# Modulation chunks of a stretch summed in one held PSUM bank and turned once, in a 16-expert two-block kernel

## The edit

The first four chunks stay as they were (`front_chunk`). The other 32 form five groups of 4 or 8 chunks. A group holds one bank for its whole stretch, the last of `to_act` for a group of 4, the last of `to_dve` for a group of 8, and that rotation goes on with three banks. Chunk n multiplies with a window of `cond_apart`, zero but for the condition at column 7 (others at 15 and 23), so that its result lands in row n of each 32-row group, and it adds to the bank. After the last chunk ScalarE copies the bank once, TensorE turns it once, VectorE sums and adds the bias once. Each half of a chunk now frees its own ring slot.

```diff
+GROUPS_OF_MODS = [(0, 4, 8), (1, 0, 4), (1, 4, 8), (2, 0, 4), (2, 4, 8)]
+SHARED = 8
 class Banks:
+    def following(self):
+        b = self.turns[-1] + 1 if self.turns else 0
+        return b if b < self.open else 0
+    def hold(self, pe):
+        self.open = len(self.banks) - 1
+        self.free(pe, self.open)
+        return self.banks[self.open]
...
-        cond_two = sb("cond_two", [P, KT, 2, 16])
+        cond_apart = sb("cond_apart", [P, KT, SHARED - 1 + 32])
...
+            def mod_chunk(which, i):
+                layer, first_chunk, n_chunks = GROUPS_OF_MODS[group[0]]
+                n = nth[0]
+                if n == 0:
+                    holder[:] = (to_act if n_chunks == 4 else to_dve), None
+                    holder[1] = holder[0].hold(pe)
+                for half in range(2):
+                    w = weights("mod", 4)
+                    for j in range(4):
+                        lhs = cond_apart[:, 4 * half + j, SHARED - 1 - n:SHARED - 1 - n + 32]
+                        ins = pe.matmul(holder[1][32 * j:32 * j + 32, :], lhs, w[:, j, :], start=n == half == 0,
+                                        stop=half == 1 and n == n_chunks - 1, skip_group_check=True)
+                    ins.then_inc(sem("mod_used"), 1)
+                    free_slot(sem("mod_used"), c(sem("mod_used")))
+                nth[0] += 1
+
+            def mods_turned():
+                group[0] += 1
+                nth[0] = 0
+                pe.wait_ge(sem("mods_copied"), group[0])
+                holder[0].release()
+                ps = to_dve.fill(pe)
+                for m in range(4):
+                    ins = pe.transpose(ps[:, m * P:(m + 1) * P], mod_row[:, (group[0] - 1) % 2, m * P:(m + 1) * P], ident)
+                close(to_dve, ins)
...
             mod_chunk(*WITH_GLA_IN[1])
             in_linear(to_act, gla_parts)
-            mod_turn(5)
...
-            for i, chunk in enumerate(BEFORE_GLA_OUT[1:]):
+            for chunk in BEFORE_GLA_OUT[1:]:
                 mod_chunk(*chunk)
-                mod_turn(8 + i)
-            mod_turn(11)
+            mods_turned()
...
-                mod_turn(mod0)
-                mod_turn(mod0 + 1)
                 mod_chunk(*WITH_ROUTER[layer][2])
                 mod_chunk(*WITH_ROUTER[layer][3])
-                mod_turn(mod0 + 2)
-                mod_turn(mod0 + 3)
+                mods_turned()
...
-                        mod_turn(28 + 2 * hd + d - 1)
...
+            def take_mods():            # ScalarE
+                act.wait_ge(sem("dve_tile_ready"), marks["mod_turned", 2 + n])
+                act.wait_ge(sem("mod_used"), marks["mods_summed", n + 1])
+                bank = banks[3 if GROUPS_OF_MODS[n][2] == 4 else 7]
+                act.activation(mod_row[:, n % 2, :], bank[:, :], ACT.Identity).then_inc(sem("mods_copied"), 1)
...
+            def take_mods():            # VectorE
+                which, i, n = GROUPS_OF_MODS[groups_taken[0]]
+                ps = take()
+                parts_of = ps.rearrange("p (m j r) -> p r m j", m=4, j=4)
+                if which == 2:
+                    v(dve.tensor_reduce(into(2), parts_of[:, SHARED:SHARED + n], AX, add))
+                    took(dve.tensor_reduce(into(3), parts_of[:, 2 * SHARED:2 * SHARED + n], AX, add))
+                else:
+                    took(dve.tensor_reduce(into(which), parts_of[:, 0:n], AX, add))
```

More of the change, by code:

```diff
@@ L202, with __init__, free, release @@
 class Banks:
-    def __init__(self, banks, ready, taken):
+    def __init__(self, banks, ready, taken, turns):
         self.banks, self.ready, self.taken, self.n = banks, ready, taken, 0
+        self.turns, self.open = turns, len(banks)
+    def following(self):
+        b = self.turns[-1] + 1 if self.turns else 0
+        return b if b < self.open else 0
+    def free(self, pe, b):
+        filled = [n for n, at in enumerate(self.turns) if at == b]
+        if filled:
+            pe.wait_ge(self.taken, filled[-1] + 1)
+    def hold(self, pe):
+        self.open = len(self.banks) - 1
+        self.free(pe, self.open)
+        return self.banks[self.open]
+    def release(self):
+        self.open = len(self.banks)
     def fill(self, pe, ahead=0):
         n = self.n + ahead
-        if n >= len(self.banks):
-            pe.wait_ge(self.taken, n - len(self.banks) + 1)
-        return self.banks[n % len(self.banks)]
+        if n == len(self.turns):
+            b = self.following()
+            self.free(pe, b)
+            self.turns.append(b)
+        return self.banks[self.turns[n]]
     def read(self, eng):
         eng.wait_ge(self.ready, self.n + 1)
-        return self.banks[self.n % len(self.banks)]
+        return self.banks[self.turns[self.n]]
     def step(self):
@@ L417, in unit_view @@
             return unit_bank(n, kind, b).rearrange("p (a n) -> p a n", a=2)
+        act_turns, dve_turns = [], []
         def act_banks():
-            return Banks(banks[:4], sem("act_tile_ready"), sem("act_tile_taken"))
+            return Banks(banks[:4], sem("act_tile_ready"), sem("act_tile_taken"), act_turns)
         def dve_banks():
-            return Banks(banks[4:], sem("dve_tile_ready"), sem("dve_tile_taken"))
+            return Banks(banks[4:], sem("dve_tile_ready"), sem("dve_tile_taken"), dve_turns)
         rows_from = ROOM - 1024 - ROW_TILES * P
@@ L807, in _, with front_chunk @@
             mods_done = [0]
-            def mod_chunk(which, i, between=None):
+            def front_chunk(which, i, between=None):
                 ps = to_act.fill(pe)
@@ L817, in mod_chunk @@
                         k = 4 * half + j
-                        lhs = (cond_two[:, k].rearrange("p v r -> p (v r)") if which == 2
-                               else cond[:, k:k + 1].to_broadcast([P, 32]))
-                        ins = pe.matmul(ps[32 * j:32 * j + 32, :], lhs, w[:, j, :], start=half == 0, stop=half == 1)
+                        ins = pe.matmul(ps[32 * j:32 * j + 32, :], cond[:, k:k + 1].to_broadcast([P, 32]), w[:, j, :],
+                                        start=half == 0, stop=half == 1)
                 close(to_act, ins)
@@ L825, in mod_chunk @@
                 mods_done[0] += 1
+            group, nth, holder = [0], [0], [None, None]
+            def mod_chunk(which, i):
+                layer, first_chunk, n_chunks = GROUPS_OF_MODS[group[0]]
+                n = nth[0]
+                assert (which, i) == (layer, first_chunk + n)
+                if n == 0:
[11 more added lines that the diff above has]
+            def mods_turned():
+                assert nth[0] == GROUPS_OF_MODS[group[0]][2]
+                group[0] += 1
[6 more added lines that the diff above has]
+                close(to_dve, ins)
+                marks["mod_turned", 3 + group[0]] = to_dve.n
+                marks["mods_summed", group[0]] = c.now(sem("mod_used"))
             def mod_turn(n):
@@ L841, in x_turned @@
                 input_turned(x_in, "x_turned")
-            mod_chunk(0, FRONT[0], between=x_turned)
-            mod_chunk(0, FRONT[1])
+            front_chunk(0, FRONT[0], between=x_turned)
+            front_chunk(0, FRONT[1])
             mod_turn(0)
@@ L847, in _ @@
             mod_turn(1)
-            mod_chunk(0, FRONT[2])
-            mod_chunk(0, FRONT[3], between=lambda: mod_turn(2))
+            front_chunk(0, FRONT[2])
+            front_chunk(0, FRONT[3], between=lambda: mod_turn(2))
             mod_turn(3)
+            pe.wait_ge(sem("cond_apart"), 1)
             h = lambda k: hh[:, k, T:TC]
@@ L908, in _ @@
             in_linear(to_act, gla_parts)
-            mod_turn(4)
             mod_chunk(*WITH_GLA_IN[1])
             in_linear(to_act, gla_parts)
-            mod_turn(5)
             in_linear(to_act, gla_parts)
@@ L918, in _ @@
             in_by_token(to_act, gla_parts)
-            mod_turn(6)
             mod_chunk(*WITH_GLA_IN[5])
             in_by_token(to_act, gla_parts)
-            mod_turn(7)
             in_by_token(to_act, gla_parts)
@@ L973, in experts @@
                 norm_sum([sq[:, k, 0:T] for k in range(KT)], T, each=sem("sq_ready"))
-                mod0 = (12, 24)[layer]
                 mod_chunk(*WITH_ROUTER[layer][0])
@@ L1022, in experts @@
                     gather(to_act, j, PAIRED)
+                bank_zero = max(j for j in range(KT) if act_turns[first_in + j] == 0)
                 base, lows0 = len(USED) * layer, len(MOE_SPLIT) * layer
@@ L1072, in pair_in @@
                             if n == 0 and kind == "gate":
-                                pe.wait_ge(to_act.taken, first_in + max(k, KT - 1 - (first_in + KT - 1) % 4) + 1)
+                                pe.wait_ge(to_act.taken, first_in + max(k, bank_zero) + 1)
                             for r in range(2):
@@ L1272, in _ @@
                 marks["lru_xb", 2 * j], marks["lru_xb", 2 * j + 1] = to_act.n - 1, to_act.n
-                if j == 2:
-                    mod_turn(16)
                 if j in WITH_LRU_IN:
```

(88 more changed lines are left out.)

## The program it belongs to

```python
# first block, layer 0 and 1: 6 vectors of 1024 from the condition c
mod = silu(c) @ ada_w[layer] + ada_b[layer]            # [1024] @ [1024, 6144]
# second block: the same weights for two conditions
mod  = split(silu(c)     @ w_mod[l] + b_mod[l], N_MOD)
modc = split(silu(c_ctx) @ w_mod[l] + b_mod[l], N_MOD)
x = x + mod[2] * mixer(modulate(rmsnorm(x), mod[0], mod[1]))
x = x + mod[5] * ffn(modulate(rmsnorm(x), mod[3], mod[4]))
```

## The kernel as it stood

| | before |
|---|---|
| time, median of 3 runs | 1690.12 us (1687.91 to 1692.53) |
| span of the profiled execution | 1684.7 us |
| TensorE matmuls busy | 1619.0 us, 96% |
| VectorE busy | 1031.1 us, 61% |
| ScalarE busy | 660.7 us, 39% |
| chain that ended last, by engine | PE 81%, DVE 9%, DMA 5%, ACT 3%, issue 2% |
| HBM, mean over the span | 232 GB/s |

### Its profile

How to read it: one execution, slowest core, us unless ns; L and a number is a source line. 1 busy time by engine, 2 the same in 40 slices (tenths; PEclk the granted TensorE clock), 3 DMA queues, 4 the chain that set the end, 5 groups by cost and what they waited for, 6 DMA issues and landing times.

```text
span 1684.7 us, 24205 instructions
## 1 busy us (share of the span) xinstructions
PE 1619.0 (96%) x9779; PEld 1257.1 (75%) x9779; DVE 1031.1 (61%) x1608; ACT 660.7 (39%) x936; POOL 0.2 (0%) x4
## 2 busy tenths in 40 slices
PE   6999999999998998999999989999999999999998
PEld 3787756766786866567667868977646788999998
DVE  3656654423785466444338868348757754689886
ACT  3444423323653434323226563333234432254443
POOL 0000000000000000000000000000000000000000
PEclk9999899999999998999999999999999999999999
DMA  9967688888996696877979952326712333645540
GB/s 351 307 202 251 216 342 346 318 343 329 362 341 230 218 360 236 321 306 299 365 309 371 338 166 76 126 90 211 244 56 75 100 101 125 200 144 189 190 154 26
DMA packets 188246, 393.12 MB, mean 233 GB/s; under 512 B 11365, under 2 KB 102232, under 8 KB 174824
## 3 DMA queue, kind: packets, MB, share of 16 engines
q1 hardware_dynamic: 186462, 390.20, 64.9%
q10 hardware_dynamic: 1674, 1.38, 0.3%
HBM read 390.51 MB, written 1.05 MB: 232 GB/s over the span
## 4 chain that ended last, share of the span: by engine, by line
PE 81%; DVE 9%; DMA 5%; ACT 3%; issue 2%; ACTq 0%; SPq 0%; DVEq 0%
PE bank L684 10%; PE bank L1599 8%; PE bank L1049 8%; PE bank L1350 5%; PE bank L1076 4%; PE bank L1112 4%; PE bank L1062 4%; PE bank L1610 4%; PE bank L1145 3%; PE bank L711 3%; DMA ring<-in_moe_w_up_dram 3%; PE bank L820 3%; PE bank L728 3%; PE bank L1130 2%; PE bank L744 2%; PE bank L879 2%
## 5 line engine op out<-in xcount | busy, mean ns | idle before, releaser
L2561 DVE TENSOR_TENSOR parts<-ring,parts 128x2048 fp32r<-128x2048 f32 x84 | 191.7, 2290 | 169.4 <-ACT parts L1906 168.9
L1697 ACT ACTIVATE work<-bank 128x256 f32<-128x256 f32 (+4 forms) x240 | 107.1, 454 | 412.3 <-PE bank L684 61.6
L1906 ACT ACTIVATE parts<-ring 128x2048 fp32r<-128x2048 f32 x84 | 160.0, 1916 | 151.1 <-DMA ring<-in_moe_w_up_dram 51.6
L684 PE MATMUL bank<-hh,ring 128*128 128x256 f32 x640 | 143.3, 383 | 4.9 <-ACT hh L1744 2.7
L684 PEld LDWEIGHTS bank<-hh,ring 128*128 128x128 f32 x640 | 122.0, 192 | 25.6 <-issue 9.0
L1049 PE MATMUL bank<-parts 128*128 128x512 f32 x576 | 132.5, 391 | 0.0
L1599 PE MATMUL bank<-parts 128*128 128x256 f32 x1056 | 128.6, 283 | 1.5 <-DVE parts L3182 1.5
L1599 PEld LDWEIGHTS bank<-parts 128*128 128x128 f32 x1056 | 127.6, 192 | 2.3 <-issue 2.3
L1049 PEld LDWEIGHTS bank<-parts 128*128 128x128 f32 x576 | 107.6, 188 | 27.2 <-issue 4.9
L1076 PE MATMUL bank<-ring,work 128*64 128x512 f32 x512 | 114.4, 599 | 4.2 <-DMA ring<-in_moe_w_up_dram 4.2
L3138 DVE TENSOR_TENSOR parts<-ring,parts 128x2048 fp32r<-128x2048 f32 x37 | 84.8, 2292 | 16.9 <-ACT parts L2206 16.3
(11 more groups left out here) (354 smaller groups left out, 2753.5 us busy)
## 6 DMA issues: line engine op xcount, KB each, us to landing
ring<-in_moe_w_gate_dram SPq DMA_DIRECT2D x64, 1024.0 KB, 9.4
ring<-in_moe_w_up_dram SPq DMA_DIRECT2D x64, 1024.0 KB, 6.5
ring<-in_moe_w_down_dram SPq DMA_DIRECT2D x64, 1024.0 KB, 8.8
ring<-in_ada_w_dram SPq DMA_DIRECT2D x48, 1024.0 KB, 8.1
ring<-in_w_in_dram SPq DMA_DIRECT2D x32, 1024.0 KB, 5.9
ring<-in_w_mod_dram SPq DMA_DIRECT2D x24, 1024.0 KB, 7.5
ring<-in_w_up_dram SPq DMA_DIRECT2D x22, 1024.0 KB, 5.1
ring<-in_gla_w_in_dram SPq DMA_DIRECT2D x12, 1024.0 KB, 8.6
```

The lines of the kernel that those rows point to most:

```text
L684: ins = pe.matmul(ps[:, 0:n], w[:, k, m * P:(m + 1) * P], rhs(k), start=k == 0, stop=k == kt - 1)
L1697: act.activation(dst, view, func, **kw).then_inc(tiles.taken, 1)
L1906: act.activation(moe_w[:, i % 3, 0, :], ring[:, g % RING, :], ACT.Identity)\
L2561: dve.tensor_tensor(moe_w[:, i % 3, 1, :], ring[:, (MOE_AT[layer] + AT[n, kind, half, 0]) % RING, :], moe_w[:, i % 3, 0, :].bitcast(F32), ...
```

## Measured

Run time went up by 0.91%.

The changed kernel takes 1705.15 us (median of 4, 1702.88 to 1709.69) against 1691.32 us for the kernel before, measured with it. The ratio is 1.0091 with a 95% interval of 1.0073 to 1.0109: about 0.9% slower, where 0.5% faster was forecast.

What follows compares the result with a forecast made beforehand. TensorE was taken to set the time in the GLA input, LRU mixer and second block's heads. Turns 8.4, slots 1, routers 1, less 1 for banks and copy: some 9 us saved, giving 1681 us, range 1673 to 1690.

Steps and rivals of the forecast that it cites:

- the charge for the banks: One bank fewer in a rotation, mostly made good by chunks or turns no longer taking banks: 1 us with the copy wait.
- the wait for the copy: At each group's end TensorE waits for the copy, as the last turn already did; inside a joint 1 us charge.
- The strongest way to a slower end: In the heads, three banks too few: 2 us stall in each of eight steps, 16 us, time near 1697 us.
- The price of a turn: In GLA input, LRU mixer and heads, each removed turn saves 0.44 us: 19 turns, 8.4 us.
- The LRU stretch's seven turns: In the LRU mixer, seven of eight turns go at 0.44 us each, as part of the 8.4 us.
- slots freed by halves: In the LRU stretch, each half frees its slot, so the last load may start 0.9 us sooner: 1 us gain.
- The routers: At the two routers, eight turns become two and VectorE has less work: 1 us gain on both.

## Review

### Why the prediction was wrong

**The main cause.** The eight PSUM banks form two rotations of four, one emptied by ScalarE and one by VectorE. There are three groups of eight chunks: one in the GLA stretch (the first layer's mixer), one in the LRU stretch (the second layer's) and one in the heads of the second block. They hold a bank out of VectorE's rotation, and with three banks TensorE waits for VectorE. With the sums moved to ScalarE's rotation, and all else kept, the kernel took 1685.86 us, ratio 0.997 (0.995 to 0.9989) to the kernel before. With one bank of VectorE's rotation then left out of use over the same stretches, and nothing else changed, it took 1707.78 us, ratio 1.0097 (1.0069 to 1.0125), 21.9 us more. The change itself measured 1.0091. With the GLA group alone moved the ratio was 1.003 (1.0013 to 1.0047), so the GLA stretch has about half of the loss. The other half is put down to the heads: in the LRU stretch nothing else fills that rotation while the group is open, and no trace shows a wait for VectorE there.

**The step that failed** is the charge for the banks, put as "one bank fewer in a rotation, mostly made good because the chunks or turns no longer take banks of it", at 1 us together with the wait for the copy. The bank alone costs 21.9 us; the wait for the copy is 0.80 us before the turn in the GLA and in the LRU stretch, and none is seen in the heads. The charge counts fills over a whole stretch. What matters is the densest place: in the GLA stretch, after four fills of VectorE's rotation in a row, the first chunk waited 2.92 us for the bank to hold; of the four fills that turn the context (the second input), the fourth waited 5.32 us, 1.41 before; and three fills in a row in the heads waited 2.49, 2.06 and 1.21 us, none before. No turn stood within these runs of fills in the old kernel, so taking the turns out did not shorten them, and the lost bank was missed here.

**The strongest way to a slower end** was named in the right kind, too few banks in the heads, but with the wrong place and form: a stall of 2 us in each of eight steps, and a time near 1697 us. There were three stalls, all at the steps that fill three banks in a row, 5.8 us in all, and the GLA stretch, where no stall was foreseen, lost more by the trace: it became 8.10 us longer and the heads 4.66 us.

**What a wait costs was sized too small.** The waits were counted at their own length. The matmuls behind some of them ran slower: at a granted clock of 0.50, the 1.2 GHz level, right after the 2.92 us, a chunk took 3.64 us in place of 1.92. And TensorE frees the slots of the weight ring late, so the loads behind came late: after the 5.32 us, at 81 to 92 us, the DMA engines moved 27 GB/s, 248 behind the same fills before.

**The price of a turn was right, where TensorE sets the time.** It was put at 0.44 us. Seven turns went in each of the three stretches, 3.1 us; the prediction counted five in the GLA stretch, because its window begins at 84 us and two of that stretch's eight turns stand before it. With the sums in ScalarE's rotation the trace shows the GLA stretch and the heads 4.2 and 3.6 us shorter than before the change. In the GLA stretch waits came and went as well: the 1.41 us that the context's last fill waited before, for the bank of a turn, went, and 1.10 us for the bank to hold came.

**The LRU stretch's seven turns were worth nothing.** I counted 3.1 us there, and 1 us for slots freed by halves, on the ground that the last load hangs on a slot that TensorE frees. The load did start 0.6 us sooner within the stretch, but took 9.86 us in place of 8.11, in a place where the DMA engines were already full (share 1.06 before). The output matmuls, now behind more idle time, took 8.81 us for what took 7.03, at a mean clock of 0.78 in place of 0.84. With VectorE's rotation whole, this stretch still takes 2.4 us more than before.

**The routers lost what they were to gain.** I put 1 us on them, with less work for VectorE and so shorter waits for it. The stretches ahead of the experts' gathering did become shorter, by 1.1 us in the two layers together. But TensorE had a longer wait at their end (3.69 and 4.98 us, 1.84 and 2.01 before), and the gathering behind it took 9.08 and 10.77 us, 7.49 and 8.98 before, at a mean clock of 0.81 and 0.76 in place of 1.00 and 0.82. With VectorE's rotation whole it still takes 9.52 and 9.90 us.

These two accounts are read from the traces; no run put the turns of the LRU stretch or of the routers back alone. They may be why the variant with all sums in ScalarE's rotation gained 4.7 us (1690.53 - 1685.86) and not 9.

**Not the cause:** the zero-padded condition windows. A chunk's matmul has a median of 592 ns before and after.

The Trainium skill, in Perfetto Trace Analysis, section Optimization Strategy, says that the same gap repeating on the engine that should be saturated can mean that there isn't enough SBUF or PSUM for the next tile. The three like gaps before one group of matmuls in the heads, which came with the bank out of use and went with all four banks in use, agree.

### What to carry to other kernels

A PSUM bank that is held for a long sum is paid for by whoever else uses that rotation. Look for the longest run of fills with no reader in between, and for the reader's longest work between two emptyings there, not at the mean number of fills. Here the rotation whose reader was less busy could spare the bank (ScalarE was busy for 38% of the span, VectorE for 60%): the waits to get it were 1.10 and 0.47 us. And taking filler work from TensorE pays only where TensorE sets the time: in front of a load that comes late anyway, as in the LRU stretch, it turned into waiting, and the matmuls behind the wait ran slower than before.

### What the hardware showed unexpectedly

Short waits were followed by matmuls at the lower clock in some places and not in others. After TensorE's idle time from 46.82 to 49.74 us the granted clock of the next 4 us was 0.50, and the chunk took 3.64 us. With a wait of 1.94 us in the same place (the GLA sum alone in ScalarE's rotation) it took 3.35 us, and with a wait of 1.10 us (all sums there) 2.86 us; the clock from 50 to 54 us was 0.71 then. With no wait, before the change, it was 1.00 and the chunk took 1.92 us. The windows of the run with 1.10 us, with the columns stretch, length, PE, PEld, DVE, ACT, POOL busy, clock, DMA share, GB/s:

```profile
46.00:50.00 4.00, 2.90 (x21) 0.98 (x19) 3.40 (x5) 1.99 (x4) 0.00 (x0) 0.86 1.06 373
50.00:54.00 4.00, 4.00 (x29) 3.17 (x22) 2.73 (x4) 0.00 (x0) 0.00 (x0) 0.71 1.10 350
```

The Trainium skill, in TensorE: Matmul & The Clock Gate, section HAM oscillation — how this bites in real kernels, describes matmuls that start cold after each wait for a DMA. This case's rows agree for one wait on a PSUM bank, with a clock of 0.50 after it, but not for each. The heads had the same three waits in three of the traces, and 16 like matmuls a step. Behind the wait of some 2.5 us these took 3.72, 5.41 and 5.41 us, behind that of 2.06 us 5.41, 6.11 and 3.72 us, and behind that of 1.2 us 3.72 us each time. So the length of the wait alone does not say what follows.
